# The third part of w_ada summed on VectorE instead of multiplied on TensorE

### What does this kernel compute?

```
mod = silu(c) @ w_ada + b_ada            # 1024 x 6144; shift1|scale1|gate1|shift2|scale2|gate2
h   = rmsnorm(x) * (1 + scale1) + shift1
proj = h @ w_in                          # conv B|C|u, q, k, v, gate_a, gate_b
y_a = (B * dwconv3(C * u)) @ w_out_conv
y_b = diff_attention(q, k, v) @ w_o_attn # 8 heads
x   = x + gate1 * ((sigmoid(gate_a)*y_a + sigmoid(gate_b)*y_b) @ w_merge)
h   = rmsnorm(x) * (1 + scale2) + shift2
x   = x + gate2 * moe(h)                 # top 4 of 32 experts
out = rmsnorm(x)
```

### What was edited?

Part 2 of w_ada is no longer multiplied on TensorE. VectorE adds its eight chunks, each weighted by its column of silu(c), into `ada_acc` (128 x 2048, in `r_gb`); then one product with a matrix of ones (`ada_sum`) sums the 128 rows. Chunks 0 to 3 of part 2 travel behind weight chunks 3 to 6 and are added in VectorE's steps 2 to 5; chunks 4 to 7 travel behind 18, 20, 22 and 24, all through buffer 4, and are added in steps 16, 18, 20 and 22. Part 1 is used ahead of products 7 to 14. `ada_sum` stands ahead of product 23. The three later `mod_step`s follow products 24, 25 and 26; the convolution's taps stand in steps 17, 19 and 21; router weights, router bias and scaled b_down one or two steps later; the convolution's low and high parts move to the space of k.

```diff
-ADA_FROM = 3
-STREAM = [("w", n) for n in range(ADA_FROM)]
-_ada = [("ada", b, k) for b in (1, 2) for k in range(KD)]
-for _n in range(ADA_FROM, len(CHUNKS)):
+ADA_AT = {7 + k: ("ada", 1, k) for k in range(KD)}
+ADA_AT.update({3 + k if k < 4 else 10 + 2 * k: ("ada", 2, k) for k in range(KD)})
+ADA_ADDED = {2 + k if k < 4 else 8 + 2 * k: k for k in range(KD)}
+ADA_SUMMED = 23
+STREAM = []
+for _n in range(len(CHUNKS)):
     STREAM.append(("w", _n))
-    if _ada:
-        STREAM.append(_ada.pop(0))
+    if _n in ADA_AT:
+        STREAM.append(ADA_AT[_n])
...
+    if STREAM[_n][0] == "ada" and not _wide:
+        _b = WIDE - 1
...
-         19: [("modt", 0)], 20: [("modt", 1)], 21: [("modt", 2)], 22: [("modt", 3)]}
-
-LATE_LOADS = 20
-CONV_TAPS, CONV_HI, CONV_LO, ROUTER_WEIGHTS, ROUTER_BIAS, BDOWN_SCALED = (18, 19, 20), 23, 24, 23, 25, 27
+         20: [("modt", 0)], 24: [("modt", 1)], 25: [("modt", 2)], 26: [("modt", 3)]}
+
+LATE_LOADS = 23
+CONV_TAPS, CONV_HI, CONV_LO, ROUTER_WEIGHTS, ROUTER_BIAS, BDOWN_SCALED = (17, 19, 21), 23, 24, 25, 27, 28
...
-        b_parts = at("b_parts", o_bp, 2048, F32R)
+        b_parts = at("b_parts", o_k, 2048, F32R)
...
+        ada_acc = r_gb[:, :]
...
-            if what[0] == "ada":
+            if what[0] == "ada" and what[1] == 2:
+                eng.wait_ge(ada_added, what[2] + 1)
+            elif what[0] == "ada":
                 eng.wait_ge(ada_used, KD * what[1] + what[2] + 1)
...
                 elif early == 2:
                     wait_product(sp, OC1, 1)
                     wait_evacuated(sp, OC1, 1)
+                    sp.wait_ge(gates_ready, 2)
...
+            def ada_sum():
+
+                pe.wait_ge(mod_ready, 4)
+                pe.wait_ge(ada_added, KD)
+                for g in range(4):
+                    m = pe.matmul(ps[32 * g:32 * g + 32, 6, :], ones[:, 0:32], ada_acc[:, 512 * g:512 * g + 512],
+                                  start=True, stop=True)
                 m.then_inc(ada_used, 1)
...
             for n in range(len(CHUNKS)):
 
-                what = STREAM.index(("w", n)) + 1
-                if what < len(STREAM) and STREAM[what][0] == "ada":
-                    ada_chunk(*STREAM[what][1:])
+                if n in ADA_AT and ADA_AT[n][1] == 1:
+                    ada_chunk(*ADA_AT[n][1:])
+                if n == ADA_SUMMED:
+                    ada_sum()
...
                     act.wait_ge(conv_ready, 1)
-                    act.wait_ge(gates_ready, 2)
+                    act.wait_ge(scores_done, H)
...
-                    act.wait_ge(ada_used, 3 * KD)
+                    act.wait_ge(ada_added, KD)
...
-                v.wait_ge(ada_used, (2, 4, KD, 2 * KD, 3 * KD)[b])
+                v.wait_ge(ada_used, (2, 4, KD, 2 * KD, 2 * KD + 1)[b])
...
+            def ada_add(k):
+
+                wait_chunk(v, ("ada", 2, k))
+                src = front_chunk(STREAM.index(("ada", 2, k)))[0][:, :]
+                if k == 0:
+                    ins = v.tensor_scalar(ada_acc, src, cs32[:, k, 0:1], None, ALU.mult)
+                else:
+                    v.wait_ge(ada_added, k)
+                    ins = v.scalar_tensor_tensor(out=ada_acc, in0=src, scalar=cs32[:, k, 0:1], in1=ada_acc,
+                                                 op0=ALU.mult, op1=ALU.add)
+                ins.then_inc(ada_added, 1)
...
                 if not steps or steps[0][0] != "att":
                     split_next()
+                if n in ADA_ADDED:
+                    ada_add(ADA_ADDED[n])
```

More of the change, by code:

```diff
@@ L322, in block_kernel @@
         slot_landed = [sem(f"slot{n}_landed") for n in range(NSLOT + TWICE)]
+        ada_added = sem("ada_added")
         ada_used, up_used, down_used = sem("ada_used"), sem("up_used"), sem("down_used")
@@ L664, in ada_chunk @@
                                   start=(k == 0), stop=(k == KD - 1))
+                m.then_inc(ada_used, 1)
+            def ada_sum():
[4 more added lines that the diff above has]
+                                  start=True, stop=True)
                 m.then_inc(ada_used, 1)
@@ L1517, in split_next @@
                         split(n + 2)
-                what = STREAM.index(("w", n))
-                if STREAM[what + 1:what + 2] and STREAM[what + 1][0] == "ada" and STREAM[what + 1][2] == KD - 1:
-                    mod_rows(STREAM[what + 1][1] + 2)
+                if ADA_AT.get(n) == ("ada", 1, KD - 1):
+                    mod_rows(3)
+                if n == ADA_SUMMED:
+                    mod_rows(4)
                 ends = n == LAST_CHUNK[p]
```

### What does the profiler show before the change?

The page is one execution under the profiler, slowest core; times in us unless marked ns, Lnnn a source line. Parts: engine busy times, 40 slices in busy tenths (PEclk is TensorE's granted clock), DMA queues, the critical chain, the costliest instruction groups (busy, mean ns, idle before and its releaser), DMA issues.

```text
span 1211.6 us, 15177 instructions
## 1 busy us (share of the span) xinstructions
PE 1151.4 (95%) x6027; PEld 536.3 (44%) x6027; DVE 409.5 (34%) x795; ACT 208.5 (17%) x333; POOL 19.7 (2%) x40
## 2 busy tenths in 40 slices
PE   5999999999999999998989999999999999999997
PEld 4787889985333333333323333333333333333332
DVE  3547755673222232222222222222322222222222
ACT  3346644341010110101010101010110101010001
POOL 1000110000000000000000000000000000000000
PEclk8999999999999999999999999999999999999998
DMA  9997555699999999999999999999999999999994
GB/s 337 374 366 294 209 209 187 243 367 370 397 431 426 431 426 431 427 430 427 430 427 430 427 430 427 430 427 429 427 428 428 429 427 429 428 428 428 429 427 184
DMA packets 59394, 470.55 MB, mean 388 GB/s; under 512 B 5871, under 2 KB 11196, under 8 KB 32742
## 3 DMA queue, kind: packets, MB, share of 16 engines
q1 hardware_dynamic: 56644, 467.99, 93.3%
q10 hardware_dynamic: 2722, 2.16, 0.6%
HBM read 469.08 MB, written 1.06 MB: 388 GB/s over the span
## 4 chain that ended last, share of the span: by engine, by line
PE 69%; DMA 26%; DVE 2%; ACT 1%; issue 1%; SPq 1%; DVEq 0%; POOLq 0%; POOL 0%; ACTq 0%
PE ps L1019 21%; DMA expert<-in_w_down 16%; PE ps L788 15%; PE ps L1057 15%; DMA expert<-in_w_gate_up 9%; PE ps L993 4%; PE ps L964 2%; PE ps L732 2%; PE ps L663 1%; PE ps L945 1%; PE ps L1044 1%; ACT r_work L1259 1%; DMA ada_first<-in_w_ada 1%; DVE r_v L1695 1%; SPq L440 0%
## 5 line engine op out<-in xcount | busy, mean ns | idle before, releaser
L1019 PE MATMUL ps<-expert,r_work 128*64 128x512 f32 x2048 | 450.8, 593 | 9.6 <-DMA expert<-in_w_gate_up 8.8
L1019 PEld LDWEIGHTS ps<-expert,r_work 128*64 128x64 f32 x2048 | 146.7, 137 | 296.4 <-issue 281.0
L1057 PE MATMUL ps<-expert,r_work 128*64 128x512 f32 x1024 | 233.4, 606 | 24.3 <-DMA expert<-in_w_down 16.1
L1686 DVE TENSOR_SCALAR r_v<-ps 128x512 f32<-128x512 f32 x32 | 22.1, 692 | 367.8 <-PE ps L1019 367.8
L1057 PEld LDWEIGHTS ps<-expert,r_work 128*64 128x64 f32 x1024 | 72.8, 139 | 162.9 <-issue 136.9
L1255 ACT ACTIVATE r_v<-r_v 128x512 f32<-128x512 f32 x32 | 20.2, 630 | 710.4 <-DVE r_v L1686 710.4
L1706 DVE TENSOR_TENSOR r_work<-ps,r_gb 64x512 f32<-64x512 f32 x64 | 44.1, 689 | 169.5 <-PE ps L1057 169.1
L1368 DVE TENSOR_TENSOR w_lo<-stage,w_hi 128x2048 fp32r<-128x2048 f32 x36 | 82.3, 2289 | 55.9 <-ACT w_hi L1115 55.9
L788 PE MATMUL ps<-x_hi,w_hi 128*128 128x256 f32 x304 | 87.6, 288 | 0.0
L788 PE MATMUL ps<-x_lo,w_hi 128*128 128x256 f32 x304 | 86.0, 283 | 0.0
L788 PE MATMUL ps<-x_hi,w_lo 128*128 128x256 f32 x304 | 85.9, 283 | 0.0
(11 more groups left out here) (219 smaller groups left out, 868.3 us busy)
## 6 DMA issues: line engine op xcount, KB each, us to landing
expert<-in_w_gate_up SPq DMA_DIRECT2D x128, 2048.0 KB, 27.0
expert<-in_w_down SPq DMA_DIRECT2D x64, 2048.0 KB, 20.3
stage<-in_w_in SPq DMA_DIRECT2D x24, 1024.0 KB, 5.7
stage<-in_w_ada SPq DMA_DIRECT2D x16, 1024.0 KB, 7.2
ada_first<-in_w_ada SPq DMA_DIRECT2D x16, 256.0 KB, 6.3
ada_first<-in_w_ada SPq DMA_DIRECT2D x8, 512.0 KB, 11.3
stage<-in_w_o_attn SPq DMA_DIRECT2D x4, 1024.0 KB, 7.7
stage<-in_w_merge SPq DMA_DIRECT2D x4, 1024.0 KB, 5.6
```

The source lines that it names most:

```text
L1019: mm = pe.matmul(ps[CAP * g:CAP * g + CAP, j, :], xg[:, 2 * (k % 4) + k // 4, :], buf[:, col:col + 512], start=False, stop=(k == KD - 1))
L1057: mm = pe.matmul(ps[CAP * half:CAP * half + CAP, 3, :], aT[:, ch, CAP * g:CAP * g + CAP], expert[n][:, col:col + 512], start=(q == 0), sto ...
```

### What were the times without the change?

| | |
|---|---|
| median of three runs | 1209.57 us |
| the profiled execution's own time | 1213.39 us |
| its span | 1211.6 us |
| TensorE busy | 1151.4 us (95%) |
| VectorE busy | 409.5 us (34%) |
| ScalarE busy | 208.5 us (17%) |
| read from memory | 469.08 MB, 388 GB/s over the span |

### Did it help?

New time over old: 1.0034, so close to no change.

The changed kernel takes 1215.19 us (median of five runs, 1214.65 to 1215.40) against 1210.00 for the kernel before in the same comparison; the ratio is 1.0034, interval 1.0021 to 1.0048. That ratio is 4.1 us at 1210; the medians lie 5.2 apart. The prediction was 1214.2, 4.6 more. So 8 us of TensorE's work went, and the kernel became a little slower.

The account below looks back on a forecast made before the run. TensorE bounds the front, transfers the expert stage, whose start is tied to TensorE. -7.96 + 0.99 + 0.7 + 0.6 + 6.6 + 2.8 + 0.4 + 0.5 = +4.6 us on 1209.6 gives 1214.2, range 1209.0 to 1218.0.

Parts of the forecast that it names:

- What the front is worth: Stage before the experts: ending X us later there moves the whole expert stage by X, both ways.
- Eight chunks: TensorE's front: part 2's eight chunks, 0.99 us each, go, -7.96 us in all.
- Early steps: Products 3 to 6: product 4 waits for VectorE's low weights, +0.7 us; product 6's weights taken as costing nothing, 0 to 0.7.
- Step 15: Product 15 ends 0.99 us earlier, but attention's next operand isn't ready, so the transposes wait: +0.6 us.
- The hole: Ahead of product 23: TensorE idles at `ada_sum` until VectorE's last addition is done, 6.6 us (5.8 to 8.1).
- The clock: Behind the pause at `ada_sum`: TensorE's clock falls to half speed for a while, +2.8 us (0 to 3.4).
- The late waits: Products 27 and 30 wait for a bank because VectorE's moved work delays `merge_a` and `merge_b`: +0.4 and +0.5 us.
- B: Rival: the pause at `ada_sum` comes but the clock holds; +1.8 us, 1211.4 us, chance 0.20.
- C: Rival: no pause at `ada_sum`, as if the last addition were early; -4.8 us, 1204.8 us, chance 0.10.
- D: Rival: early buffers starve TensorE; product 6 waits 2.9 us for weight chunk 6; +7.5 us, 1217.1 us, chance 0.20.

Follow-up runs that it names:

- e7: The kernel before with 20 unused matmuls (4.80 us) ahead of product 23; 1214.91 us, ratio 1.0040 to the kernel before.
- e3: The changed kernel with 27 unused matmuls run ahead of `ada_sum`'s wait, so TensorE isn't idle there; 1213.38 us, ratio 1.0022 to the kernel before.
- e4: The changed kernel with router weights, router bias and scaled b_down a step earlier (24, 27, 27); 1213.74 us, ratio 1.0028 to the kernel before.
- e2: The changed kernel with the last addition ahead of `split(24)` in VectorE's step 22; 1212.04 us, ratio 1.0015 to the kernel before.
- e1: The changed kernel with `ada_sum` one product later, ahead of product 24; 1205.92 us, ratio 0.9964 to the kernel before.
- e6: e5 with part 1 used ahead of products 8 to 15 instead of 7 to 14; 1203.42 us, ratio 0.9949 to the kernel before.
- e5: The changed kernel with the changes of e1, e2 and e4 together; 1204.38 us, ratio 0.9956 to the kernel before.

### Why was the prediction right, step by step?

- **What the front is worth: right.** One us of the front is one us of the time (e7), and the expert stage kept its length.
- **Eight chunks, -7.96: too small.** The chunk itself is 0.99 or 1.00, but a product behind one takes 5.95 us and one behind another product or attention's small steps 5.76 (72.72 and 150.28 in the chain of after; both stand in the earlier trace rows, 5.95 against 5.78, and I read past them). That is 0.19 more for each that went. From before to after, product 22's end moved 10.04 us earlier (202.19 to 192.15). Without the 1.25 of the start and the 1.54 of moved `mod_step`s (0.48 and 1.06 that now come later) that is 7.25 (0.19 of it is product 22's, which no longer stands behind the 1.06 us of a `mod_step`); I had 7.96 - 0.7 - 0.6 = 6.7.
- **Early steps, +0.7 for products 3 and 4: right.** Product 4 starts at 54.51, net of the start 1.14 earlier; I had 1.25. Weight chunk 6 was issued at 55.59, right behind the first addition (54.28 + 1.28), and landed in 5.5 us. The 57.0 that I had is 55.75 with the 1.25 of the start taken off. Product 6 did not wait: 120 matmuls, products 4 to 6, stand in one piece of the chain.
- **Step 15, +0.6: too small.** The wait was 0.8, and attention's small steps behind it took 1.69 us (148.59 to 150.28) where they had taken 1.33 (153.69 to 155.02): 1.2 in all.
- **The hole, 6.6: 6.73** (192.15 to 198.88). The addition took 2.35 us, as taken from VectorE's other instruction with two full inputs (2.29). The tensor_scalar took 1.28 (I had 1.3).
- **The clock, +2.8: 2.3.** Mechanism right, size a little off, and within what executions differ by. In after the clock came back 5 us after TensorE had resumed and not 5.5, and e3 gives back 2.34. In e4, behind a pause of the same 6.7 us, it came back 6 us after, and the loss was 2.8. The Trainium skill (TensorE: Matmul & The Clock Gate, "Part 1: The HAM clock gate") says that an idle TensorE goes back to 1.2 GHz and gets 2.4 GHz again after sustained work; the trace of after agrees, with 0.50 from about 197 to 204.
- **The late waits, +0.4 and +0.5: 0.5 and 0.6**, and 1.3 together with the slower products behind them. e4 shows their cause and this price.
- **Sum.** -7.25 + 0.99 + 6.73 + 2.33 + 1.33 = +4.1, against 4.10 in the fronts and 4.1 by the ratio. The prediction had +4.6, and is this near partly because its errors have different signs: 0.6 too much for products 3 to 22 and 0.5 for the clock, 0.4 too little for the late waits and 0.1 for the hole.
- **The medians.** I carried over that the profiled execution of before was 3.8 us above the median. Of that 2.4 us are seen when its execution is set beside that of after: 1.25 at the start, where its clock fell early at 18.9, and 1.17 in the last scatter. By the medians the changed kernel came out 5.2 us slower, by the ratio 4.1; from the 1209.57 that I started with, the ratio gives 1213.7. So it is in part luck that 1214.2 lies 1.0 from the measured 1215.19.
- **Rivals.** B (the clock holds) fell: 0.50 from about 197 to 204. What I put down for it was misread: the 0.99 of the earlier trace rows hides that the clock fell at 681, behind one of the waits of 2.2 us, and twice more by 800. C (no pause) fell. D (product 6 starves) fell for after, with 0 us, but its place is real: product 6 waited 0.7 us in e2, 1.0 in e1 and 1.1 in e6, whenever TensorE was earlier or chunk 6 later. It is 1 us and not 2.9.

### What carries over to other kernels?

When work is taken off the engine that sets the pace and its sum is handed back at one point, look at who makes the last term and when that can start: here it could not start before the end of the product ahead, so 9 us (hole and clock) hung on one constant, and moving the sum one product later turned 4.1 us slower into 4.4 us faster. Count for a pause of TensorE its length and the clock's loss as well: here 1.6 us behind a pause of 3.0, 2.3 behind 4.3, and 2.3 and 2.8 behind 6.7. A mean clock of 0.99 over a long stretch doesn't show that it held through every wait. Set two traces on a common landmark before you subtract them.

### What did the runs show of the hardware?

- **The start differs between executions of the same code by 3.3 us.** The first full pass of a product starts at 26.30 (e1), 26.63, 27.65, 27.84, 27.97, 28.34, 28.85, 29.22, 29.36 and 29.59 us (before), one for each kernel here. In e1 the clock was at 1.00 all through 18 to 28; in after it was at 0.50 from about 20 to 23; in before it was low from 18.9 to 25.7.
- **A chunk of w_ada costs more than its own time**: 0.19 us on the product behind it, with `ada_sum` too (5.95 us behind it in e5, where the next product takes 5.75). Product 22 in before takes 5.95 us too, behind the 1.06 us of a `mod_step` (196.24 in the earlier trace rows); behind the 0.48 us of one nothing is lost. Why is not shown.
- **VectorE waits for GpSimd.** In after, a low part of 2.29 us took 3.27 beside GpSimd's affine_select (56.03 to 57.98 by GpSimd's timeline), and in e2 the tensor_scalar of 1.28 took 2.97 (55.30 to 58.27, beside 55.24 to 57.20). In before VectorE idled at that time. If it can only begin when GpSimd has ended, the ends would be 57.98 + 2.29 = 60.27 (60.13 measured) and 57.20 + 1.28 = 58.48 (58.27 measured): close to that. The Trainium skill says the same (SBUF — State Buffer, "SBUF: two separate sides"): the two engines share one pair of ports, and when VectorE's instruction needs both ports for one input or has two inputs in SBUF, whoever comes second is blocked until the other's instruction has ended. It cost TensorE nothing in after. In e2 weight chunk 6, which takes the buffer of that addition, was issued only at 58.30, behind its late end, and product 6 waited the 0.7 us named above.

```profile
56.03 1.95 POOL L617 TENSOR_SCALAR_AFFINE_SELECT r_bias<-r_bias 128x2048 f32<-128x2048 f32 x1 [47.24 <-DMA r_bias<-bias_rows]
```
```profile
55.30 2.97 DVE L1347 TENSOR_SCALAR r_gb<-stage,r_cu 128x2048 f32<-128x2048 f32 x1
```
